# One query slab ahead of the attention scores, and two high parts ahead of the eleventh tanh

**Profiler page.** How to read it: one execution, slowest core, us unless ns; L and a number is a source line. 1 busy time by engine, 2 the same in 40 slices (tenths; PEclk the granted TensorE clock), 3 DMA queues, 4 the chain that set the end, 5 groups by cost and what they waited for, 6 DMA issues and landing times.

```text
span 1063.7 us, 19995 instructions
## 1 busy us (share of the span) xinstructions
PE 1046.0 (98%) x8174; PEld 979.7 (92%) x8174; DVE 586.0 (55%) x1108; ACT 563.5 (53%) x892; POOL 677.8 (64%) x359
## 2 busy tenths in 40 slices
PE   8999999999999999999999999999999999999997
PEld 6998999998898999999999989999988979999996
DVE  6789478355656631223358876793648545212334
ACT  8655854434656544444464567544346654444443
POOL 3986749737794457754477958596277644686442
PEclk9999999999999999999999999999999999999999
DMA  7543544624543655555555534445255255555553
GB/s 300 179 159 139 193 135 157 185 89 157 199 161 137 214 187 192 197 196 184 196 179 179 179 128 173 156 159 160 76 201 193 107 179 191 188 195 198 192 187 117
DMA packets 63338, 183.39 MB, mean 172 GB/s; under 512 B 18576, under 2 KB 19088, under 8 KB 63248
## 3 DMA queue, kind: packets, MB, share of 16 engines
q1 hardware_dynamic: 47936, 172.48, 45.8%
q10 hardware_dynamic: 15312, 9.64, 3.4%
HBM read 179.47 MB, written 2.62 MB: 171 GB/s over the span
## 4 chain that ended last, share of the span: by engine, by line
PE 76%; DVE 14%; POOL 2%; issue 2%; ACT 2%; DMA 2%; DVEq 1%; ACTq 0%; SPq 0%; POOLq 0%
PE psum L550 23%; PE psum L552 22%; PE psum L551 22%; DVE sb_conv L2072 2%; DVE sb_region_c L1959 1%; POOL sb_low L447 1%; DVE sb_tiny L2049 1%; DMA sb_x<-x 1%; PE psum L1153 1%; ACT sb_high L437 1%; DVE sb_low L447 1%; DVE sb_m L2132 1%; DVEq L2048 1%; DMA sb_raw<-weights 1%; PE psum L944 1%
## 5 line engine op out<-in xcount | busy, mean ns | idle before, releaser
L447 POOL TENSOR_TENSOR sb_low<-sb_raw,sb_high 128x1024 fp32r<-128x1024 f32 x257 | 619.0, 2429 | 296.9 <-ACT sb_high L437 284.4
L437 ACT ACTIVATE sb_high<-sb_raw 128x1024 fp32r<-128x1024 f32 x322 | 339.7, 1061 | 350.8 <-DMA sb_raw<-weights 313.1
L550 PE MATMUL psum<-sb_h_both,sb_high 128*128 128x256 f32 x1640 | 455.9, 278 | 4.6 <-POOL sb_low L447 2.5
L551 PE MATMUL psum<-sb_h_both,sb_high 128*128 128x256 f32 x1640 | 453.4, 276 | 0.0
L552 PE MATMUL psum<-sb_h_both,sb_low 128*128 128x256 f32 x1640 | 453.3, 276 | 0.0
L550 PEld LDWEIGHTS psum<-sb_h_both,sb_high 128*128 128x128 f32 x1640 | 307.9, 188 | 7.2 <-issue 6.3
L551 PEld LDWEIGHTS psum<-sb_h_both,sb_high 128*128 128x128 f32 x1640 | 308.1, 188 | 0.9
L552 PEld LDWEIGHTS psum<-sb_h_both,sb_low 128*128 128x128 f32 x1640 | 308.1, 188 | 0.0
L447 DVE TENSOR_TENSOR sb_low<-sb_raw,sb_high 128x1024 fp32r<-128x1024 f32 x65 | 87.1, 1340 | 88.9 <-ACT sb_high L437 88.6
L2072 DVE SCALAR_TENSOR_TENSOR sb_conv<-psum,sb_param,sb_conv 128x255 f32<-128x255 f32 (+1 forms) x144 | 58.1, 473 | 35.7 <-ACT sb_conv L1475 35.5
L2370 DVE SCALAR_TENSOR_TENSOR sb_sq<-sb_th,psum 128x512 f32<-128x512 f32 x22 | 15.1, 688 | 105.8 <-ACT sb_th L1683 105.8
(11 more groups left out here) (316 smaller groups left out, 1591.0 us busy)
## 6 DMA issues: line engine op xcount, KB each, us to landing
sb_raw<-weights SPq DMA_DIRECT2D x322, 512.0 KB, 3.3
sb_pre_gain<-pre_gains ACTq DMA_DIRECT2D x6, 512.0 KB, 4.4
sb_post_gain<-post_gains ACTq DMA_DIRECT2D x6, 512.0 KB, 4.5
sb_kx<-mem SPq DMA_DIRECT2D x2, 512.0 KB, 4.3
sb_x<-x SPq DMA_DIRECT2D x1, 1024.0 KB, 10.6
t_dram<-sb_sq ACTq DMA_DIRECT2D x4, 256.0 KB, 3.0
out<-sb_x SPq DMA_DIRECT2D x4, 256.0 KB, 2.1
m_dram<-sb_m ACTq DMA_DIRECT2D x8, 64.0 KB, 3.9
```

Of the source, the lines that this page charges most:

```text
L437: nc.scalar.activation(high(n), raw[n % RAWS], ACT.Copy).then_inc(high_ready, 1)
L447: eng.tensor_tensor(low[k], raw[k], high(n).bitcast(F32), ALU.subtract).then_inc(low_ready[k], 1)
L550: pe.matmul(out, a[0], b[0], start=start, stop=False, **kw)
L551: pe.matmul(out, a[0], b[1], start=False, stop=False, **kw)
```

**Starting point.**

| | before |
|---|---|
| median of three runs | 1066.37 us |
| the profiled execution's own time | 1065.51 us |
| its span | 1063.7 us |
| TensorE busy | 1046.0 us (98%) |
| VectorE busy | 586.0 us (55%) |
| ScalarE busy | 563.5 us (53%) |
| GpSimd busy | 677.8 us (64%) |
| chain that ended last, TensorE's share | 76% |

**Reference program.**

```python
proj = h @ w_in
(a_q, a_k, a_v, i_q, i_k, i_w, b_qkv, b_a, b_b, g_a, g_b) = split(proj)
# attention branch: the indexer picks topk keys for each query, then softmax over them
y_a = _dsa_attention(rope(a_q), rope(a_k), a_v, rope(i_q), rope(i_k), i_w, topk)
# linear attention branch: causal convolution of 4 taps, silu, then the gated delta rule by chunks
qkv = silu(causal_conv(b_qkv, conv_w))
bq, bk, bv = split(qkv)
o_b = _gated_delta_rule(l2norm(bq), l2norm(bk), bv, g, beta)
y = sigmoid(g_a) * y_a + sigmoid(g_b) * rms_norm(o_b)
return y @ w_out
```

**Modification.** TensorE multiplies slab 0 of bq after bk and ahead of the scores, in the bank next in turn; the wait for `e_cum` moves with it. Slabs 1 to 3 of bq follow the scores, in the fixed banks 4, 5 and 6. In ScalarE's order a call of `high_parts` is put in ahead of the tanh of slab 10 (bv 2).

```diff
                 for i in range(4):
                     wide(("bk", i), h, (dve_conv, ("silu", i)))
+                pe.wait_ge(*act_gdn.at(layer, "e_cum"))
+                wide(("bq", 0), h, (dve_conv, ("silu", 4)))
                 for c in range(TILES):
                     pe.wait_ge(*dve_idx.at(layer, ("bias", c)))
...
-                pe.wait_ge(*act_gdn.at(layer, "e_cum"))
-                for i in range(4):
-                    wide(("bq", i), h, (dve_conv, ("silu", 4 + i)))
+                for i in range(1, 4):
+                    wide(("bq", i), h, (dve_conv, ("silu", 4 + i)), (3 + i,))
...
                 for j in range(HEADS // 2):
                     copy(flat(pt0[:, 2 * j:2 * j + 2, :]), bank(("pt0", j)), pe_att, ("pt0", j), act_att, ("pt0", j), 2)
+                high_parts(ahead(("bv", 2), 4))
                 conv_tanh(10)
                 act.wait_ge(*dve_gdn.at(layer, ("kk", 3)))
```

**Outcome.** New time over old: 0.995, so faster.

The changed kernel takes 1060.89 us (median of 4 runs, 1060.17 to 1061.63), against 1066.45 us for the kernel before in the 4 runs beside it: a ratio of 0.995, 95% interval 0.9939 to 0.9962, so 4.1 to 6.5 us less.

What follows compares the result with a forecast made beforehand. TensorE was taken to set the time, idle for only 17.7 us of the span. 1066.4 - 1.6 (scores, net) - 2.5 (ga 1) = 1062.3, with half a microsecond allowed for new waits: 1062.8 us, range 1061.6 to 1064.8.

Steps and rivals of the forecast that it cites:

- the three places where the gain was looked for: TensorE's two gaps at the scores in each layer (0.6 and 2.0 us), and the wait ahead of ga 1.
- two waits for VectorE's silu products: Scores waiting for early bk slabs' silu, 0.6 us, and bq 0 for bk 3's, 2.0 us, both layers; 2.6 us go.
- the gap named "issue": TensorE at the scores: bq 0 waits for bk 3's bank until VectorE ends its silu, 2.0 us in both layers.
- 2.5 us go: Ahead of ga 1: earlier high parts in ScalarE's idle 4.2 us remove TensorE's waits of 1.36 and about 1.2 us.
- I allow half a microsecond for new small waits: Whole kernel: nearly all gain reaches the end, but new small waits add half a microsecond to 1062.3.
- the sum of 1062.3: Whole kernel: 1066.4 less 1.6 us net at the scores and 2.5 us at ga 1, before the allowance.
- The strongest way to the other side: Second high part holds ScalarE for bv 3's first piece; tanh and solve's transfers late, TensorE waits: 1068 us; slower 0.04.

**Why the prediction was wrong in its size.**

The prediction was 1062.8 us, with a range of 1061.6 to 1064.8; the kernel took 1060.89 us. The direction held, and so did the three places where the gain was looked for; the gain was larger: 3.6 us were forecast, 4.9 to 5.6 us measured by medians, 4.6 us between the two profiled executions.

**The main cause of the gain** is that the wait of TensorE ahead of slab 1 of ga went, in both layers. GpSimd's queue there was a low part, a power of 16 columns (2.91 us) and another low part, and began only when ScalarE rounded a piece behind its tanh and the issuing of four transfers, at 157 us in the first layer of the kernel before:

```profile
154.91 0.60 ACT L1480 ACTIVATE psum<-sb_conv 128x512 f32<-128x512 f32 x1 [4.21 <-DVE sb_conv L2072]
154.91 2.08 ACTq L1541 DMA_DIRECT2D m_dram<-sb_m  x4
157.10 1.06 ACT L437 ACTIVATE sb_high<-sb_raw 128x1024 fp32r<-128x1024 f32 x1 [1.58 <-issue]
```

With the two high parts put in alone the kernel fell from 1065.76 to 1063.06 us, and TensorE's starts moved by 1.80 and 1.34 us across that place. With the power put ahead of the late low part instead, and ScalarE left as it was, the starts moved by 1.80 and 1.39 us, and the kernel took 1062.77 us: it was GpSimd's serial row, set off late, that TensorE waited for.

**The scores: the net gain right, by two errors that cancel.** The forecast took away two waits for VectorE's silu products in each layer (2.6 us in all), set against them a new wait of some 0.5 us in each layer for bq's first low part, and expected 1.6 us. The starts moved by 0.77 and 0.80 us, 1.57 us together. But with the high part for it rounded ahead of ScalarE's first tanh, so that no new wait was left (1059.79 us), they moved by 1.62 and 1.75 us. So the old waits were worth 3.4 us instead of 2.6, and the new waits (0.60 and 0.66 us of idle time) took 1.8 us back instead of 1.0. With the slab put ahead alone the kernel took 1063.54 us against 1065.76.

One step here was wrong and did no harm, by luck: the forecast had both silu products end while TensorE multiplies bq 0, until about 102.1 us. That of bk 3 ended at 106.45 us, behind the row maxima of the first scores in VectorE's order, and only 1.1 us ahead of the score group that takes its bank.

The reading of the gap named "issue" as a wait for the bank of the last bk slab holds: with bq in another bank the gap was gone in both layers, and in the three kernels that have the gap (before, high parts alone, power first) TensorE started 0.10 us after that silu's end in both layers. The other thing that TensorE waits for at that place, `e_cum`, was ready at 76.1 us in the first layer of the kernel before.

**The step that failed: the term "2.5 us go" for ga 1 was too small.** The wait ahead of ga 1 was priced at the idle times that the trace shows (1.36 and 1.18 us); the starts moved by 3.1 to 3.2 us. Two things were left out. These lines of the kernel before show them:

```profile
160.51 0.28 PE L552 MATMUL psum<-sb_h_both,sb_low 128*128 128x256 f32 x1
160.69 0.38 PE L550 MATMUL psum<-sb_h_both,sb_high 128*128 128x256 f32 x1
...
163.57 1.05 PE L724 MATMUL psum<-sb_conv 128*128 128x128 f32 x8
165.98 0.36 PE L550 MATMUL psum<-sb_h_both,sb_high 128*128 128x256 f32 x1 [1.36 <-POOL sb_low L447]
```

- Idle time is counted from the modelled end of the last matmul, and without a wait the next one starts ahead of that end. Before, the eight matmuls ahead of ga 1 started at 163.57 and ga 1 at 165.98, 2.41 us later; after, at 162.99 and 163.80, 0.81 us later, ahead of the modelled end at 164.04. The 1.36 us of idle time thus stood for 1.60 us. In the second layer 1.18 us stood for 1.43 us (2.24 us before, 0.81 us after).
- A stall too short to be shown as idle time: before, ga 0's second piece began at 160.69 us, 0.18 us after the matmul ahead of it where 0.11 us is the pace, and the next two starts were slow too; its low part had ended at 160.63. The starts of that slab came 0.18 us earlier after the change, and this is part of the 1.80.

The Trainium skill, in Perfetto Trace Analysis, section Tensor Engine Instruction (MATMUL, LD_WEIGHTS), says that the end time of a TensorE instruction in a profile is estimated and not observed. The traces fit that: matmuls shown as 0.28 us long start 0.11 us apart.

**"I allow half a microsecond for new small waits": in the changed kernel's profiled execution they did not come.** Between the first layer's ga 1 and the second layer's scores its starts moved by only 0.04 us, and behind the second ga 1 by another 0.26 us to the good side. The lower bound of 1061.6 stood 0.7 us below the sum of 1062.3, and the term for ga 1 alone was short by 0.6 us.

**What is left.** With 3.1 us for ga 1 and no allowance the sum is 1066.4 - 1.6 - 3.1 = 1061.7 us, at the lower end of the range, and 0.8 us above the measured 1060.89. Some of that can be the level it starts from: 1066.4 is the median of three runs, and 22 later ones have 1065.76, from which the same sum gives 1061.1. Which of the two levels belongs to the four runs of the changed kernel is not shown.

**The strongest way to the other side: half seen.** The forecast's way to a slower kernel was that the second high part holds up ScalarE, and the tanh and the transfers behind it come late. It did wait 1.14 us for TensorE to use bv 3's first piece. But it ended at 153.5 us, ahead of VectorE's last tap, for which the tanh still waited 0.53 us.

**The two parts add up at their places.** It could have been that TensorE's gain at the scores only lengthens the wait ahead of ga 1. With the slab alone that wait was 1.14 us in the first layer against 1.36, since ScalarE's and VectorE's work for bq and bv moved along. The starts gained 1.5 us at the scores with the slab alone and 3.1 us at ga 1 with the high parts alone, and 1.6 and 3.2 us with both; by medians 2.2 and 2.7 us alone stand against 4.9 to 5.6 us together.

What stays open: each part alone lost 0.9 to 1.0 us between the layers in its profiled execution, the changed kernel nothing. With the high parts alone the loss was a wait at the start of the feed-forward block (0.98 us by the starts), and the starts lost time there with the slab alone (0.31 us) and with the power first (0.54 us) too. In these three kernels the transfer of a piece of weights for that place took 5.6 to 6.3 us to land, against 5.0 us before and 5.1 us in the changed kernel. Whether that belongs to the kernels or to the single executions is not shown. With the slab alone a wait of 0.27 us at the memory keys came on top. Whether one of the two high parts would do, and what the fixed banks of slabs 1 to 3 of bq do by themselves, was not tried.

**What to carry to other kernels.**

Where the bottleneck engine is busy at 98%, sum its waits place by place, and price each by the starts of its instructions on both sides against an undisturbed place of the same shape: here idle times of 0.60 to 1.36 us cost some 0.2 to 0.3 us more than they showed. When the releaser of a wait is the last link of an in-order queue, read the whole row that the queue ran since it was last idle: here, moving a short instruction of another stage out from between two urgent ones gained as much as starting the row sooner. Where banks turn, look up which earlier tile holds the bank of the next one before believing a gap that the profile puts down to nothing. And when a forecast sum comes out right, check its terms one by one: at the scores a gain and a loss were each too small by 0.8 us.

**What the runs showed of the hardware.**

A power of 128x16 elements on GpSimd took 2.90 to 2.92 us by the profile in both layers of all six kernels, longer than the subtraction of 128x1024 elements beside it (2.40 us). On TensorE the waits that were priced cost 0.2 to 0.3 us more than the idle time shown ahead of them: at the first matmul of bq in the changed kernel the start came 0.88 us after the one before it instead of 0.11 us, where 0.60 us of idle time is shown, and the next two starts took 0.31 us instead of 0.23.
